# Prompt sums of squares on ScalarE and VectorE, class rows copied out of normalised prompt rows, bias rows on four column tiles, page suffix by doublings

### Which function is being tuned?

```python
def rmsnorm(x, g):
    xf = x.astype(jnp.float32)
    y = xf * lax.rsqrt(jnp.mean(xf * xf, axis=-1, keepdims=True) + RMS_EPS)
    return (y * g.astype(jnp.float32)).astype(x.dtype)
...
    # fox_sample: the sum of the log forget values of all later positions of the cache
    past_suffix = jnp.flip(jnp.cumsum(jnp.flip(past_lf, axis=1), axis=1), axis=1) - past_lf
    bias_k = jnp.concatenate([past_suffix, -g_new], axis=1)
...
    # dilated_group_attend: the bias of a key is looked up by its distance
    rel = table_g[t5_bucket(steps * dil)]
    s = s + rel.astype(jnp.float32).T[None, :, None, :]
```

### What does the change do?

Sums of squares of the prompt rows: ScalarE squares x_ctx in two halves and VectorE adds them up over the 16 blocks to two rows of partials, so that PE sums over partitions with 2 matmuls, not 16, behind slab 2, not slab 3. GpSimd multiplies by the norm's weights meanwhile; the scaling by the root is shared by VectorE and GpSimd. The whole block now stands ahead of everything else in ScalarE's queue, and ahead of the jobs in VectorE's. The class rows are copied out of the normalised prompt rows; their own load, squares, 16 matmuls and norm are gone. Bias rows: ten rounds of one matmul become three of up to four, each chunk on its own 32 output partitions. The suffix over 16 pages is made of 4 additions at distances 1, 2, 4, 8, not of 15, and its jobs move from slabs 8 and 9 to slabs 6 and 8. The masks among the constants (all but the first 256 columns of 1360) load ahead of slab 4, not ahead of slab 0.

```diff
+REL_ROUNDS = -(-len(REL_CHUNKS) // 4)
+HALVES = (slice(0, KT // 2), slice(KT // 2, KT))
...
 def plan():
-    for n in range(len(REL_CHUNKS)):
-        JOBS[3 + n // 2].append(("rel", n))
-    JOBS[8].append(("lfp", 0))
-    JOBS[9].append(("lfa", 0))
+    for n in range(REL_ROUNDS):
+        JOBS[3 + n].append(("rel", n))
+    JOBS[6].append(("lfp", 0))
+    JOBS[8].append(("lfa", 0))
...
# SyncE
-            sp.dma_start(cst[:], I["consts"]).then_inc(c_ld, 16)
+            sp.dma_start(cst[:, 0:C_LOW], I["consts"][:, 0:C_LOW]).then_inc(c_ld, 16)
...
                 if s == 2:
                     sp.dma_start(x_ctx[:].rearrange("p k t -> p (k t)"), I["x_ctx"]).then_inc(xc_ld, 16)
-                    sp.dma_start(x_cls[:].rearrange("p k t -> p (k t)"), I["x_cls"]).then_inc(xc_ld, 16)
+                if s == 4:
+                    sp.dma_start(cst[:, C_LOW:], I["consts"][:, C_LOW:]).then_inc(mask_ld, 16)
...
# GpSimd
-            pool.wait_ge(xc_ld, 32)
-            pool.tensor_tensor(sq_ctx[:], x_ctx[:], x_ctx[:], ALU.mult).then_inc(sqc_ok, 1)
-            pool.tensor_tensor(sq_cls[:], x_cls[:], x_cls[:], ALU.mult).then_inc(sqc_ok, 1)
...
-            pool.wait_ge(rsc_ok, 1)
-            pool.wait_ge(g_ld, 16)
-            for n, k in enumerate(halves):
-                link(pool.tensor_tensor(x_ctx[:, k], x_ctx[:, k], rs_ctx[:].unsqueeze(1).broadcast_to(half), ALU.mult))
-                pool.tensor_tensor(x_ctx[:, k], x_ctx[:, k], gcols[:, 0, k].unsqueeze(2).broadcast_to(half), ALU.mult).then_inc(nrmc_ok, 1)
-                if n == 0:
-                    load_unit(0, 0)
-                    load_unit(0, 1)
+            pool.wait_ge(g_ld, 16)
+            for n, k in enumerate(HALVES):
+                pool.wait_ge(sqc_ok, n + 1)
+                pool.tensor_tensor(x_ctx[:, k], x_ctx[:, k], gcols[:, 0, k].unsqueeze(2).broadcast_to(half), ALU.mult).then_inc(xg_ok, 1)
+            pool.wait_ge(sq_ok, 1)
+            load_unit(0, 0)
+            load_unit(0, 1)
             pool.wait_ge(rsc_ok, 1)
+            pool.wait_ge(xg_ok, 2)
+            k = HALVES[1]
+            pool.tensor_tensor(x_ctx[:, k], x_ctx[:, k], rs_ctx[:].unsqueeze(1).broadcast_to(half), ALU.mult).then_inc(nrmc_p, 1)
+            k = HALVES[0]
+            pool.wait_ge(hctx_hi_ok, 1)
+            pool.wait_ge(hcls_ok, 1)
+            pool.tensor_tensor(h_ctx_lo[:, k], x_ctx[:, k], h_ctx_hi[:, k].bitcast(F32), ALU.subtract).then_inc(hctx_ok, 1)
...
# TensorE
-                g, c, width = REL_CHUNKS[n]
-                mm(ps[0:HG, B_A + n % 2, 0:width], tables[:, HG * g:HG * g + HG], picks[:, c:c + width], start=True, stop=True).then_inc(full[b], 1)
+                for j, (g, c, width) in enumerate(REL_CHUNKS[4 * n:4 * n + 4]):
+                    ins = mm(ps[OWN * j:OWN * j + HG, B_A + n % 2, 0:width], tables[:, HG * g:HG * g + HG], picks[:, c:c + width],
+                             start=True, stop=True, skip_group_check=True)
+                ins.then_inc(full[b], 1)
...
-                if s == 3:
-                    pe.wait_ge(sqc_ok, 1)
-                    for k in range(KT):
-                        ins = mm(ps[:, B_O, 0:XC], ones, sq_ctx[:, k, :], start=k == 0, stop=k == KT - 1)
-                    ins.then_inc(ssc_mm, 1)
-                    pe.wait_ge(sqc_ok, 2)
-                    for k in range(KT):
-                        ins = mm(ps[:, B_S, 0:CLS], ones, sq_cls[:, k, :], start=k == 0, stop=k == KT - 1)
+                if s == 2:
+                    pe.wait_ge(sumc_ok, 2)
+                    for n in range(2):
+                        ins = mm(ps[:, B_O, 0:XC], ones, sums_ctx[:, n, :], start=n == 0, stop=n == 1)
                     ins.then_inc(ssc_mm, 1)
...
# ScalarE: prompt_rows() is called ahead of split(0), not at s == 4
             def prompt_rows():
+                act.wait_ge(xc_ld, 16)
+                for k in HALVES:
+                    act.activation(sq_ctx[:, k], x_ctx[:, k], ACT.Square).then_inc(sqc_ok, 1)
                 act.wait_ge(ssc_mm, 1)
                 act.activation(rs_ctx[:], ps[:, B_O, 0:XC], ACT.Sqrt, bias=col(M_EPS), scale=1.0 / DM).then_inc(rootc_ok, 1)
-                act.wait_ge(ssc_mm, 2)
-                act.activation(rs[:, N:XA], ps[:, B_S, 0:CLS], ACT.Sqrt, bias=col(M_EPS), scale=1.0 / DM).then_inc(rootc_ok, 1)
+                for k, ready in zip(HALVES, (nrmc_d, nrmc_p)):
+                    act.wait_ge(ready, 1)
+                    copy(h_ctx_hi[:, k], x_ctx[:, k]).then_inc(hctx_hi_ok, 1)
...
# VectorE: prompt_rows() is called ahead of split(0), not at s == 4; class_rows() is gone
             def prompt_rows():
+                dve.memset(lfx[:], 0.0)
+                dve.memset(suffix[:], 0.0)
+                for n, k in enumerate(HALVES):
+                    dve.wait_ge(sqc_ok, n + 1)
+                    dve.tensor_reduce(sums_ctx[:, n, :], sq_ctx[:, k].rearrange("p k t -> p t k"), AX, ALU.add).then_inc(sumc_ok, 1)
                 dve.wait_ge(rootc_ok, 1)
                 refine(rs_ctx[:], rv_ctx[:, 0, :], rv_ctx[:, 1, :], ps[:, B_O, 0:XC]).then_inc(rsc_ok, 1)
+                dve.wait_ge(rsc_ok, 1)
+                dve.wait_ge(xg_ok, 1)
+                k = HALVES[0]
+                dve.tensor_tensor(x_ctx[:, k], x_ctx[:, k], rs_ctx[:].unsqueeze(1).broadcast_to([P, KT // 2, XC]), ALU.mult).then_inc(nrmc_d, 1)
+                for k, ready in zip(HALVES, (nrmc_d, nrmc_p)):
+                    dve.wait_ge(ready, 1)
+                    for band in range(2):
+                        at = DT + 4 * OWN * band
+                        ins = dve.tensor_copy(h_cls[:, k, OWN * band:OWN * band + OWN], x_ctx[:, k, at:at + OWN])
+                    ins.then_inc(hcls_ok, 1)
+                k = HALVES[1]
+                dve.wait_ge(hcls_ok, 2)
+                dve.wait_ge(hctx_hi_ok, 2)
+                dve.tensor_tensor(h_ctx_lo[:, k], x_ctx[:, k], h_ctx_hi[:, k].bitcast(F32), ALU.subtract).then_inc(hctx_ok, 1)
...
             def page_logs(_n):
...
-                for n in range(NPG - 2, -1, -1):
-                    ins = dve.tensor_tensor(afs[:, :, n:n + 1], afs[:, :, n + 1:n + 2], lfs_[:, :, n + 1:n + 2], ALU.add)
-                    if n:
+                for n in range(4):
+                    a, b, d = suffix[:, n % 2], suffix[:, (n + 1) % 2], 1 << n
+                    ins = dve.tensor_tensor(b[:, :, 0:NPG], a[:, :, 0:NPG], a[:, :, d:NPG + d], ALU.add)
+                    if n < 3:
                         link(ins)
```

More of the change, by code:

```diff
@@ L62 @@
 REL_CHUNKS = [(g, c, min(512, SEG0[g][0] + sum(SEG[g]) - c))
-              for g in range(NG) for c in range(SEG0[g][0], SEG0[g][0] + sum(SEG[g]), 512)]
+                 for g in range(NG) for c in range(SEG0[g][0], SEG0[g][0] + sum(SEG[g]), 512)]
+REL_ROUNDS = -(-len(REL_CHUNKS) // 4)
+HALVES = (slice(0, KT // 2), slice(KT // 2, KT))
 C_ID, C_ONE, C_LOW, C_UNEG, C_UQ, C_MASK, C_U3N, C_U3Q, C_SM, C_END = (
@@ L115, in bucket_picks @@
         band, t = m // (2 * OWN - 1), m % (2 * OWN - 1)
-        d = (248 + c - 8 * t - (c + band) % CORES, 248 + c - c % 4 - 4 * m, 248 - 8 * m)[g]
+        d = (248 + c - 8 * t - (c + band) % CORES, 248 + c - 8 * t - (c + 4 * band) % CORES, 248 - 8 * m)[g]
         put(SEG0[g][0], d, (d >= 0) & (d % dil == 0) & (d <= window))
@@ L398, in build @@
         rel1 = sb("rel1", [HG, sum(SEG[1])], F32, U0 + 8192)
-        x_cls = sb("x_cls", [P, KT, CLS], F32, U0 + 16384)
-        sq_cls = sb("sq_cls", [P, KT, CLS], F32, U0 + 20480)
+        rv_ctx = sb("rv_ctx", [P, 2, XC], F32, U0 + 16384)
+        sums_ctx = sb("sums_ctx", [P, 2, XC], F32, U0 + 18496)
+        suffix = sb("suffix", [P, 2, HF, 2 * NPG], F32, U0 + 20608)
         rel = (rel0, rel1, rel2)
@@ L406, in build @@
         pTd = sb("pTd", [P, D_BLOCKS + NG, HG * DT], F32, U0 + 37280)
-        lfs = sb("lfs", [P, 2, HF, NPG], F32, U0 + 37280)
+        lfs = sb("lfs", [P, HF, NPG], F32, U0 + 37280)
         p_s = sb("p_s", [P, 384], F32, U0 + 39328)
@@ L421, in build @@
         rt = sb("rt", [P, XA], F32, Q0 + 5760)
-        rv_ctx = sb("rv_ctx", [P, 2, XC], F32, Q0 + 21632)
         rs_ctx = sb("rs_ctx", [P, XC], F32, U0 + 40864)
@@ L444, in build @@
             "c_ld", "x_ld", "xc_ld", "g_ld", "pick_ld", "wf_ld", "pt_ld", "lfp_ld", "bias_ld", "gate_ld")]
+        mask_ld = sem("mask_ld")
         late_ld = sems("late_ld", 2)
         sq_ok, ss_mm, root_ok, hown_ok, hcls_ok = [sem(x) for x in ("sq_ok", "ss_mm", "root_ok", "hown_ok", "hcls_ok")]
-        sqc_ok, ssc_mm, rootc_ok, rsc_ok, nrmc_ok, hctx_hi_ok, hctx_ok = [sem(x) for x in (
-            "sqc_ok", "ssc_mm", "rootc_ok", "rsc_ok", "nrmc_ok", "hctx_hi_ok", "hctx_ok")]
+        sqc_ok, sumc_ok, ssc_mm, rootc_ok, rsc_ok, xg_ok, nrmc_d, nrmc_p, hctx_hi_ok, hctx_ok = [sem(x) for x in (
+            "sqc_ok", "sumc_ok", "ssc_mm", "rootc_ok", "rsc_ok", "xg_ok", "nrmc_d", "nrmc_p", "hctx_hi_ok", "hctx_ok")]
         wf_h, wf_ok, zero_ok, idx_ok = sem("wf_h"), sem("wf_ok"), sem("zero_ok"), sem("idx_ok")
```

(58 more changed lines are left out.)

### Where does the old version spend its time?

One profiled execution on the slowest core, in us unless ns is written; L12 is line 12 of the kernel. 1 busy time (PEld: TensorE's weight loads), 2 busy tenths in 40 slices (PEclk: granted clock), 3 DMA queues, 4 the chain that ended last, 5 costly groups with the idle time before them and its releaser, 6 DMA issues.

```text
span 1016.6 us, 10595 instructions; the slowest of 8 cores (998.8 to 1016.6 us)
## 1 busy us (share of the span) xinstructions
PE 766.4 (75%) x4544; PEld 355.1 (35%) x4544; DVE 200.3 (20%) x302; ACT 164.7 (16%) x266; POOL 138.2 (14%) x154
## 2 busy tenths in 40 slices
PE   2869999979999799899966658666666666666664
PEld 0413336766876476566411112111111111111110
DVE  2271114323243232212111021111111111000001
ACT  0121113222232122212220121001001001000010
POOL 2582113110071102110031000000000000000000
PEclk9888788878999688788995999999999999999999
DMA  9987999999789999898896999999999999999995
GB/s 278 316 288 208 289 291 295 275 269 278 262 271 265 276 277 315 261 319 278 275 336 218 336 344 344 334 345 336 345 338 343 342 328 351 341 335 341 342 346 202
DMA packets 47617, 308.33 MB, mean 303 GB/s; under 512 B 7055, under 2 KB 7167, under 8 KB 14639
## 3 DMA queue, kind: packets, MB, share of 16 engines
q1 hardware_dynamic: 38708, 271.92, 81.4%
q0 software_dynamic: 8864, 35.75, 12.5%
HBM read 305.85 MB, written 12.71 MB: 313 GB/s over the span
## 4 chain that ended last, share of the span: by engine, by line
DMA 54%; PE 34%; ACT 1%; SPq 1%; DVE 1%; issue 1%; DVEq 0%; ACTq 0%
DMA raw<-in_w 49%; PE ps L841 13%; PE ps L826 5%; PE ps L827 4%; PE ps L828 4%; DMA kv<-in_win_k 4%; PE ps L850 2%; PE ps L1036 1%; PE ps L940 1%; DMA kv<-in_cache_fox_v,idx 1%; SPq L592 1%; PE ps L944 1%; PE ps L958 1%; PE ps L955 1%; ACT gates L1373 0%
## 5 line engine op out<-in xcount | busy, mean ns | idle before, releaser
L841 PE MATMUL ps<-raw,m_st 128*40 128x512 f32 x832 | 202.2, 608 | 111.5 <-DMA raw<-in_w 110.6
L841 PE MATMUL ps<-raw,h_own 128*40 128x512 f32 x544 | 153.9, 692 | 14.6 <-DMA raw<-in_w 14.6
L841 PEld LDWEIGHTS ps<-raw,m_st 128*40 128x40 f32 x832 | 45.8, 117 | 256.9 <-DMA raw<-in_w 134.9
L841 PE MATMUL ps<-raw,hid_st 128*40 128x512 f32 x352 | 84.3, 599 | 50.4 <-DMA raw<-in_w 47.4
L826 PE MATMUL ps<-h_ctx_hi,hi 128*128 128x264 f32 x384 | 119.1, 310 | 0.0
L827 PE MATMUL ps<-h_ctx_lo,hi 128*128 128x264 f32 x384 | 116.3, 303 | 0.0
L828 PE MATMUL ps<-h_ctx_hi,lo 128*128 128x264 f32 x384 | 116.2, 303 | 0.0
L826 PEld LDWEIGHTS ps<-h_ctx_hi,hi 128*128 128x128 f32 x384 | 81.7, 213 | 7.6 <-issue 6.4
L827 PEld LDWEIGHTS ps<-h_ctx_lo,hi 128*128 128x128 f32 x384 | 81.9, 213 | 0.0
L828 PEld LDWEIGHTS ps<-h_ctx_hi,lo 128*128 128x128 f32 x384 | 81.6, 212 | 0.0
L1443 DVE TENSOR_TENSOR lo<-raw,hi 128x1024 fp32r<-128x1024 f32 x48 | 56.8, 1222 | 106.2 <-ACT hi L1169 106.1
(11 more groups left out here) (286 smaller groups left out, 609.2 us busy)
## 6 DMA issues: line engine op xcount, KB each, us to landing
raw<-in_w SPq DMA_DIRECT2D x252, 1024.0 KB, 32.1
out_win_k<-in_win_k POOLq DMA_DIRECT2D x8, 510.0 KB, 14.9
out_win_v<-in_win_v POOLq DMA_DIRECT2D x8, 510.0 KB, 14.4
kv<-in_win_k POOLq DMA_DIRECT2D x6, 512.0 KB, 18.0
kv<-in_win_v POOLq DMA_DIRECT2D x6, 512.0 KB, 9.3
x_ctx<-in_x_ctx SPq DMA_DIRECT2D x1, 2112.0 KB, 20.4
out_win_k<-in_win_k POOLq DMA_DIRECT2D x2, 504.0 KB, 24.2
out_win_v<-in_win_v POOLq DMA_DIRECT2D x2, 504.0 KB, 23.1
```

The source lines that it names most:

```text
L841: ins = mm(ps[LO * i:LO * i + N, b_, :], st[:, k, :], w[:, 2 * u + i, :], start=k < k0 + 2, stop=k >= k1 - 2)
```

### How long did it take before?

| | before |
|---|---|
| time, median of 3 (us) | 1014.9 (1011.27 to 1018.49) |
| profiled execution: time, span (us) | 1018.42, 1016.6 |
| spans of the 8 cores (us) | 998.8 to 1016.6 |
| PE busy | 766.4 us, 75% |
| VectorE, ScalarE, GpSimd busy | 200.3, 164.7, 138.2 us |
| transfers | 308.33 MB, mean 303 GB/s |

### What did the forecast say?

The prediction took the weight stream as the bound: 7.9 + 2.6 + 1.7 = 12.2 us off it, less 1.5 us for PE's stop and other small holes, leaving about 11 us: 1004 us, range 995 to 1012.

### What happened to the run time?

Change in run time: -1.1%.

The change takes the time from 1015.44 us (median of 6, 1011.27 to 1018.49) to 1004.29 us (median of 6, 997.65 to 1015.27). The ratio is 0.9891, with a 95% interval of 0.9855 to 0.9927: 11.1 us less, 7.4 to 14.7 by the interval. The ratio is taken from the fast runs alone, and 1015.27 us was a slow one, with four cores at a granted clock of 0.82 to 0.83. The profiled execution took 997.65 us; its slowest core, core 5, spans 995.8 us.

The account below looks back on a forecast made before the run.

Parts of the forecast that it names:

- the large hole: Weight stream at 75 to 85 us: 7.9 us lost while PE waits for 15 linked adds; four doublings would close it.
- The stream sets the end: Whole span: transfer engines almost always occupied, so lost stream time is repaid only if later stretches have spare transfer time.
- the 0.58 us per link: Page suffix: 15 linked adds in 8.71 us, so four doublings at about 0.58 us each would need 2.3 us.
- The small hole: Weight stream at 40 to 60 us: 2.6 us lost to PE's sum-of-squares and single bias-row matmuls; fewer of them recover it.
- six slabs in the ring: Third bias round: PE stops until the prompt block is through; six slabs, some 20 us of transfer, were estimated to cover it.
- 1.5 for the stand: Allowance of 1.5 us taken off the gain for PE's stop behind the prompt block and for other small holes.
- The 1.7 us of the dropped load: Class rows' own transfer, 0.52 MB, goes: about 1.7 us at the 301 GB/s of 40 to 50 us.

Follow-up runs that it names:

- the one edit meant to remove it: Changed kernel with bias rounds moved from slabs 3, 4, 5 to 7, 8, 9 and first query panel's turn two slabs later: ratio 0.9888 to the old kernel.

### Why was the prediction right, and in which steps it was not?

The forecast of 1004 us met a measured 1004.29, but two steps behind it were wrong: the cause given for the large hole in the stream, and the closing of the small one. That the number came out so close was in part luck.

**The stream sets the end: borne out, within wide bounds.** The prediction took the weight stream as the bound and each lost microsecond of it as one of the time. Adding 2.1 MB of idle reads to the changed kernel between slabs 13 and 20 moved its ratio to the old kernel from 0.9891 to 0.9961, 7.1 us (2.5 to 12) for 7 us worth of bytes. In the other direction, a wait in GpSimd's queue that gave 5.6 us per core back to the stream shortened the old kernel by 5.3 us (2.0 to 8.5). "Given back" and "lost" count, here and below, each window's length times one minus the transfer share. Half a microsecond for each one lost would still fit both runs.

**The large hole would close: right. Its cause: wrong.** The prediction put the hole of 75 to 85 us down to 15 linked adds at 0.58 us each (8.71 / 15) and its closing to four doublings. The main cause of the measured outcome is another: VectorE stood held by GpSimd's long operations on the prompt rows, and the change has those finished before VectorE comes to the pages. In the old trace one add of 128x8 elements lasted 5.79 us (66.80 to 72.59) and ended with GpSimd's subtraction (72.55); the other 14 took 2.9 us. In the changed kernel GpSimd's last such operation ends at 52.1 us and the page work begins at 60.5. The runs show it from both sides. With GpSimd's two subtractions held back in the old kernel until the page work was over, the same 15 adds took 3.08 us, the loss of the stream from 70 to 100 us fell from 8.8 us per core to 2.9, and the kernel gained 5.3 us, about half of the change's gain, with nothing made shorter. With the page part of the change alone put into the old kernel, the four doublings took 13.05 us on a core where they met three GpSimd operations. And with the page part taken out of the changed kernel, the ratio was 0.9901 (0.9861 to 0.9941) instead of 0.9891. The shorter chain had a smaller share: 15 adds that nothing holds, with the clearing ahead of them, still keep PE waiting 3.9 us, and the stream then loses 2.9 us per core from 70 to 100 us in the old kernel and 3.6 in the changed one, where the doublings leave 0.1. By these traces about 6 of the 8.8 us were the hold and about 3 the page part. The term that failed is the 0.58 us per link: a link costs 0.21 us (3.09 / 15) when nothing holds it.

The Trainium skill, "SBUF — State Buffer", section "Who interferes with whom", says that a VectorE instruction with two SBUF inputs contends with a GpSimd instruction that reads SBUF, that a copy in a 2-port mode contends with GpSimd too, and that one of the two then "fully blocks". The traces agree on the hold: a two-input add grew from about 0.2 to 5.79 us, a copy of 128x512 from 0.42 to 4.74 us. On which of the two has to wait, see the last section.

**The small hole would close (2.6 us): wrong.** The prediction credited PE's saved sum-of-squares matmuls (11.1 us of PE before, 1.6 after) and the packed bias rounds. It also held that six slabs in the ring would cover PE's stand behind the prompt block. PE did stop at the third bias round at 44.2 us and reached slab 6 at 55.8, with 2.5 us of work between, and the transfer share fell to 0.73 and 0.92 in 50:60 and 60:70. Mean loss per core from 40 to 70 us: 4.0 us before, 4.2 after. The time of the matmuls saved there went into PE's waiting. That the old hole of 40 to 60 us came of those matmuls was not tested by itself. The rows of the stand, the timeline of the changed kernel on core 5:

```profile
42.26 1.92 PE L845 MATMUL ps<-raw,h_own 128*40 128x512 f32 x8
...
47.31 4.75 POOL L703 TENSOR_TENSOR h_ctx_lo<-x_ctx,h_ctx_hi 128x2112 fp32r<-128x2112 f32 x1 [0.49 <-DVE h_cls L1481]
...
48.91 5.36 DVE L1486 TENSOR_TENSOR h_ctx_lo<-x_ctx,h_ctx_hi 128x2112 fp32r<-128x2112 f32 x1 [1.34 <-ACT h_ctx_hi L1174]
48.91 2.32 ACT L1174 ACTIVATE rel<-ps 4x512 f32<-4x512 f32 x4
...
51.38 1.86 PE L863 MATMUL ps<-picks,tables 33*4 33x512 f32 x4 [7.21 <-ACT rel L1174]
...
54.40 0.67 DVE L1636 TENSOR_TENSOR nat<-ps,tmp 40x512 f32<-40x512 f32 x1
...
55.27 0.62 PE L910 MATMUL ps<-cst,nat 40*128 40x40 f32 x4 [2.02 <-ACT rel L1174]
...
55.81 3.64 PE L845 MATMUL ps<-raw,h_own 128*40 128x512 f32 x8
```

ScalarE frees the first bias bank only after its last copy of prompt rows, and VectorE's 0.67 us on the first panel waits behind a subtraction that itself took 5.36 us beside GpSimd's.

**The sum.** Forecast: 7.9 + 2.6 + 1.7, less 1.5 for the stand, about 11. Measured in the stream, as means over the cores and before rounding: 8.8 us from 70 to 100, -0.2 from 40 to 70, and 1.7 by the bytes, which gives 10.2. The 7.9 us were read from one core up to 85 us, and its losses from 85 to 95 us came on top, so the large term was a little too small and the small one 2.8 us too large; the 1.5 us taken off made good a part of that. Luck had a larger hand in the first term: what cleared GpSimd from the page work were edits to the prompt rows that the sum gives no price, and the page part alone, put into the old kernel, brought the loss from 40 to 100 us on cores 0 to 3 only from 13.2 us per core to 12.0. The 10.2 us should not be read as an exact account either: from 100 to 970 us the cores of the changed kernel lose 22.0 us, those of the old one 24.9, and no term covers that. The 1.7 us of the dropped load were not tested by themselves.

**What stays open.** GpSimd got clear of the page work by several edits at once: its squares went to ScalarE, half of its scaling and one subtraction to VectorE, and the root came earlier (ScalarE's root at 35.5 us instead of 41.9). Which of these matters most was not run. The page part's own worth is about 3 us by the traces (2.9 and 3.6 us of loss without it), and the times can't tell it from nothing. What the new stand of PE costs is read from the trace alone, since the one edit meant to remove it moved it.

### What carries over to other kernels?

Before a chain of small operations is shortened, look at its single instructions: a group's mean mixes a few held ones with many quick ones. If VectorE's long ones end when a GpSimd operation ends, move the GpSimd operation clear of everything VectorE does until the next wait of the bounding engine, not only clear of the first step. Where a ring feeds the bound, count how long the consumer may stand before the producer runs dry, from the trace, and look for a second hole behind the first.

### What did the runs show of the hardware that was not expected?

- A held VectorE instruction shows as busy, not as idle: 5.79 us for 128x8 elements, otherwise about 0.2. The table of waits doesn't list such time.
- Each held add or doubling ended 0.04 to 0.16 us after the GpSimd operation it met: 72.59 and 72.55, 63.08 and 62.93, 66.86 and 66.72. The held copy ended 0.28 us after: 75.09 and 74.81.
- The held add is on record from 66.80, yet the subtraction only from 67.91, 1.1 us later, and it lost all the same. The last doubling in the old kernel with the page part alone did likewise, starting at 67.2 against 68.34. An earlier start on record did not protect VectorE. In both cases GpSimd had just issued three stores of bias rows (66.24 to 67.90, 66.66 to 68.33). The stores alone hold nothing: with the subtractions behind all of the page work, the same stores ran from 66.55 to 68.21 and the 15 adds beside them took 3.08 us from 67.13. GpSimd's recorded times are rough, and whether it took the memory sooner than its recorded start isn't shown.
- TensorE restarted at a granted clock of 0.50, the 1.2 GHz level, after a stretch of 11.6 us with 2.5 us of work in the changed kernel (50:60), as it had after standing 9.6 us ahead of the page sums before (75:80). Slab 6 took 3.64 us for 8 recorded matmuls there; a slab at the full clock takes 1.92.
